# K and V from unnormalised tokens, and the adaLN pieces on TensorE and row-wise on VectorE

**Profile.** How to read it: one execution, slowest core, us unless ns; L and a number is a source line. 1 busy time by engine, 2 the same in 40 slices (tenths; PEclk the granted TensorE clock), 3 DMA queues, 4 the chain that set the end, 5 groups by cost and what they waited for, 6 DMA issues and landing times.

```text
span 604.1 us, 8994 instructions; the slowest of 8 cores (592.2 to 604.1 us)
## 1 busy us (share of the span) xinstructions
PE 537.5 (89%) x3382; PEld 464.8 (77%) x3382; DVE 428.5 (71%) x753; ACT 267.5 (44%) x566; POOL 245.2 (41%) x174
## 2 busy tenths in 40 slices
PE   3996787998899997776999899999989979999996
PEld 1655566896788865454998899999889978999995
DVE  1867588899487689789128655556455768899985
ACT  2124443377906575454226344333436443433345
POOL 0014443167545567465014243333331594544430
PEclk9988777788688898798979999999999899999999
DMA  8999970123031568817759999999999905998930
GB/s 242 327 317 305 320 266 0 41 71 139 1 140 70 178 231 284 293 34 264 285 196 330 348 336 332 345 345 346 335 344 334 312 2 208 311 322 321 317 124 36
DMA packets 21467, 141.22 MB, mean 234 GB/s; under 512 B 1824, under 2 KB 7984, under 8 KB 8752
## 3 DMA queue, kind: packets, MB, share of 16 engines
q1 hardware_dynamic: 21392, 140.65, 68.6%
q10 hardware_dynamic: 32, 0.00, 0.0%
HBM read 140.11 MB, written 0.52 MB: 233 GB/s over the span
## 4 chain that ended last, share of the span: by engine, by line
DVE 41%; PE 32%; DMA 15%; ACT 6%; issue 5%; POOL 1%; SPq 0%; DVEq 0%; ACTq 0%
DMA ada<-ada_dram 11%; DVE accd L789 8%; PE ps L1202 6%; DVE w_lo L1007 5%; PE ps L1175 5%; PE ps L1361 5%; DMA slot<-ffn_dram 4%; DVE xall L825 4%; DVE gt L1023 4%; PE ps L1315 3%; DVE cv L1015 3%; PE ps L1096 2%; PE ps L1234 2%; DVE dacc L953 2%; PE ps L1370 2%
## 5 line engine op out<-in xcount | busy, mean ns | idle before, releaser
L1361 PE MATMUL ps<-h,slot 128*128 128x147 f32 (+1 forms) x1408 | 178.1, 284 | 3.5 <-DVE cv L1016 2.0
L1361 PEld LDWEIGHTS ps<-h,slot 128*128 128x128 f32 x1408 | 174.2, 192 | 6.2 <-issue 2.8
L419 POOL TENSOR_TENSOR ada<-ada 128x512 f32<-128x512 f32 x72 | 96.3, 1338 | 120.8 <-ACT ada L611 115.4
L611 ACT ACTIVATE ada<-ada,csil 128x256 f32<-128x256 f32 x192 | 80.6, 496 | 7.0 <-DMA ada<-ada_dram 5.6
L789 DVE SCALAR_TENSOR_TENSOR accd<-ada,csil,accd 128x256 f32<-128x256 f32 x132 | 81.4, 680 | 0.0
L515 POOL TENSOR_TENSOR slot<-slot,gate_rows 128x1024 f32<-128x1024 f32 x22 | 54.9, 2507 | 42.5 <-DMA slot<-ffn_dram 41.9
L727 ACT ACTIVATE sg<-cv 128x145 f32<-128x145 f32 (+1 forms) x44 | 14.0, 318 | 124.4 <-DVE cv L1016 124.4
L1175 PE MATMUL ps<-xall,wk 128*128 128x256 f32 x160 | 49.5, 478 | 15.4 <-DVE xall L825 15.4
L1015 DVE SCALAR_TENSOR_TENSOR cv<-ps,cst,cu 128x145 f32<-128x145 f32 (+1 forms) x88 | 31.1, 353 | 44.1 <-ACT cu L721 44.1
L1175 PEld LDWEIGHTS ps<-xall,wk 128*128 128x128 f32 x160 | 38.8, 246 | 27.0 <-DVE xall L825 16.4
L1370 PE MATMUL ps<-gt,slot 128*128 128x145 f32 x352 | 47.7, 289 | 6.2 <-DVE gt L1027 5.8
(11 more groups left out here) (166 smaller groups left out, 875.5 us busy)
## 6 DMA issues: line engine op xcount, KB each, us to landing
slot<-ffn_dram SPq DMA_DIRECT2D x44, 1536.0 KB, 12.0
ada<-ada_dram SPq DMA_DIRECT2D x48, 1024.0 KB, 11.9
xall<-xk_dram SPq DMA_DIRECT2D x5, 1024.0 KB, 16.9
wq<-wq_dram SPq DMA_DIRECT2D x1, 4096.0 KB, 20.7
wo<-wo_dram SPq DMA_DIRECT2D x2, 2048.0 KB, 10.5
tab<-tab_dram SPq DMA_DIRECT2D x1, 1280.0 KB, 16.0
wk<-wk_dram SPq DMA_DIRECT2D x1, 1024.0 KB, 14.3
wv<-wv_dram SPq DMA_DIRECT2D x1, 1024.0 KB, 23.0
```

The costliest lines, as they stand in the source:

```text
L419: pool.tensor_tensor(w[:, 0:2, :], w[:, 0:2, :], w[:, k:k + 2, :], ALU.add).then_inc(pool_step, 1)
L611: act.activation(w[:, k, :], w[:, k, :], ACT.Copy, scale=csil[:, k:k + 1]).then_inc(ada_mul, 1)
L1361: mm = pe.matmul(ps[:, 2 * (g % 2) + z, 0:w], slot[g % NS][:, c:c + P], h[:, k, a:b], start=k == 0, stop=k == FT - 1)
```

**Timings so far.**

- time, median of 3 runs: 629.77 us (622.51 to 630.07)
- span of the profiled execution, slowest core (core 3): 604.1 us
- spans of all cores: 592.2 to 604.1 us
- TensorE matmul busy: 537.5 us, 89%
- VectorE / ScalarE / GpSimd busy: 428.5 / 267.5 / 245.2 us
- HBM read: 140.11 MB, 233 GB/s over the span

**Reference program.**

```python
def rmsnorm(x, g):
    y = x * rsqrt(mean(x * x, axis=-1) + EPS)
    return y * g
def modulation(vec, w, b):                 # six pieces of 1024
    return split(silu(vec) @ w + b, 6)
sh1, sc1, g1, sh2, sc2, g2 = modulation(c, ada_w[i], ada_b[i])
csh1, csc1, ... = modulation(c_ctx, ada_w[i], ada_b[i])
hx = rmsnorm(x, norm_w[i, 0]) * (1 + sc1) + sh1
hc = rmsnorm(xc, norm_w[i, 0]) * (1 + csc1) + csh1
# layer 0: q, k, v = h @ wqkv; per-head rmsnorm of q and k; rotary on the latents;
#          softmax(q k / 8) v over context and latent keys; @ wo
# layer 1: centred pooling of windows 2, 4, 8, 16, one 256 x 256 matrix per group
x = x + g1 * mixer(hx)
x = x + g2 * conv_ffn(rmsnorm(x, norm_w[i, 1]) * (1 + sc2) + sh2)   # 1024 -> 2 x 2816 -> 1024
# at the end rmsnorm(x, final_norm)
```

**Change tried.** Keys and values are now computed from tokens that are only multiplied by (1 + scale) x norm weight. The factor 1/rms of a token is applied afterwards: to the keys when they are taken out of PSUM (`key_out`), to the values as a per-partition factor (`rcol`, `values_out`). What the shift gives, shift @ wk and shift @ wv, is computed once (`bias_rows`, `bias_cols`) and added. So the scale pieces (units 4 to 7) are loaded and summed first, each with a quarter of token block 0 and of wk; the shift pieces follow. Only the core's own 147 columns are normalised as before, on GpSimd. Blocks 0 to 3 of values are computed among the keys instead of after the queries.

24 units are summed by TensorE. The stationary operand is 32 columns wide (`cpad`), and the eight tiles go to four groups of 32 output partitions in turn; four units can share one accumulation and one copy. Eight units go over ScalarE and GpSimd, all in the stage of the maxima. The last 16 come with output features on partitions and are summed by VectorE in FFN 0, two operations of 1024 elements each, with an accumulated output that lands in `mod`. Dummy matmuls are gone everywhere (`WARM` is zero). Two transfers are split, and one of 0.5 MB (`csb`, silu is taken of it on the core) is added.

```diff
-        WARM = (22, 6, 0, 0)
+        WARM = (0, 0, 0)
+        Q_GROUP = [8, 9, 10, 11]
+        V_UNIT = [3, 3, 5, 5, 7, 7, 9, 9]
+        S_AT = [(1, 2, 3, 4), (6, 7, 8, 9), (14, 15, 16, 17)]
+        F_AT = [i + 1 for i in range(NF)]
...
+            for i, u in enumerate(SCALE):
                 unit(u)
+                sp.dma_start(xall[:, 2 * i:2 * i + 2, 0:XW], ...).then_inc(x0_in[i], 16)
+                sp.dma_start(wk[:, 2 * i:2 * i + 2, :], wk_d[:, 2 * i:2 * i + 2, :]).then_inc(wk_in[i], 16)
+            sp.dma_start(wv[:, :, :], wv_d[:, :, :]).then_inc(wv_in, 16)
             tokens(1)
+            for u in SHIFT:
+                unit(u)
...
                 if g >= NS - 1 and left:
                     unit(left.pop(0))
-                    if g % 3 == 0 and left:
-                        unit(left.pop(0))
...
+            def x_scaled(b):
+                dve.wait_ge(xsq_ready, 4 + b)
+                for k in range(MD):
+                    ii = dve.tensor_scalar(xall[:, k, c0:c0 + w], xall[:, k, c0:c0 + w], nA01[:, k, 0:1], None, ALU.mult)
+            def key_out(b):
+                dve.wait_ge(kq_ps, b + 1)
+                dve.wait_ge(xrb_ready, b + 1)
+                dve.tensor_tensor(kg[b % 2]..., ps[:, b % 2, :]..., rbx[b % 2]..., ALU.mult).then_inc(kq_ev, 1)
+            def values_out(q):
+                for t in range(2 * q, 2 * q + 2):
+                    ii = dve.scalar_tensor_tensor(vt[:, t, :], ps[:, v_bank(q), ...], rcol[:, t:t + 1], bvb[:, z, :], ALU.mult, ALU.add)
...
+            def unit(u):
+                w = ada[u % NA][:, :, :].rearrange("p k n -> p (k n)")
+                dve.wait_ge(*ada_here(u))
+                link(dve.scalar_tensor_tensor(prod[:, :], w[:, 0:D], 1.0, csb[:, :], ALU.mult, ALU.mult, accum_out=mod[:, 2 * u:2 * u + 1]))
+                dve.scalar_tensor_tensor(prod[:, :], w[:, D:2 * D], 1.0, csb[:, :], ALU.mult, ALU.mult, accum_out=mod[:, 2 * u + 1:2 * u + 2]).then_inc(ada_dve, 1)
...
+            def unit_rows(g, i):
+                for q in range(2):
+                    for j in range(4):
+                        k = 4 * q + j
+                        mm = pe.matmul(ps[QR * j:QR * (j + 1), rows_bank(g), 0:AU], cpad[:, k, 6 - 2 * i:6 - 2 * i + QR], w[:, k, :],
+                                       start=i == 0 and q == 0, stop=i == n - 1 and q == 1, skip_group_check=True)
+                mm.then_inc(ada_pe, 1)
...
                 for i, at_ in enumerate(S_AT):
+                    if s in at_:
+                        unit_rows(R_S + i, at_.index(s))
```

More of the change, by code:

```diff
@@ L243, in trunk @@
-        MODB = 5 * 4
-        MODC = NU - 2 * NA
-        FIRST_F = next(EARLY + i for i, w in enumerate(LATE) if w[1] == "f")
-        GAP_SUMS = (range(MODB, FIRST_F), range(MODC, NU))
-        SUM_AT = []
-        for e, st, p0, p1 in LATE:
-            SUM_AT.append(max([STAGE["v"] + FIRST_MX - 1, STAGE[st] + p1 + LAG[st]] + SUM_AT[-1:]))
-        def sums_at(stage, place):
-            return [EARLY + i for i, p in enumerate(SUM_AT) if p == STAGE[stage] + place and all(EARLY + i not in r for r in GAP_SUMS)]
@@ L498, in _ @@
             norm(0)
-            for u in LATE_AP:
-                if LATE[u - EARLY][1] == "f":
-                    unit(u)
             norm(1)
@@ new lines, in _ @@
+            x_rstd(4)
+            x_rstd(5)
+            rstd_of(3)
+            act.wait_ge(sh_ready, 1)
+            act.wait_ge(xo_mul, 2)
+            for k in range(MD, FT):
+                v = xall[:, k, NKEY:NX]
+                ii = act.activation(v, v, ACT.Identity, bias=shpad[:, k, 0:1], scale=nA01[:, k, 0:1])
+            ii.then_inc(xo_act, 1)
+            key_biased(4)
+            rstd_of(4)
+            for b in range(NKB, NB):
+                query_copied(b)
+                rstd_of(b)
@@ L927, in _ @@
                     query_rest(1)
-                if z:
-                    for u, k0, k1 in parts("D", "v", t):
-                        unit(u, 0, k0, k1)
+                if z and t % 2:
+                    values_out(t // 2)
             def o_normed(jp):
@@ new lines, in _ @@
+            pe.wait_ge(init, 1)
+            pe.wait_ge(cpad_ready, 1)
+            pe.wait_ge(cst_in, 16)
+            for i in range(4):
+                unit_rows(i, 0)
+                if i:
+                    first_keys(i - 1)
+                keep_warm(X_BANK, WARM[0])
+                rows_sum(i)
+            first_keys(3)
+            values(0)
+            x_sums(0)
+            values(1)
+            project(1, 0)
+            unit_rows(R_SHIFT, 0)
+            x_sums(1)
+            project(1, 1)
@@ new lines, in _ @@
+            for i in range(1, 4):
+                unit_rows(R_SHIFT, i)
+            rows_sum(R_SHIFT)
+            values(2, range(0, FT // 2))
+            bias_rows()
+            values(2, range(FT // 2, FT))
+            bias_cols()
+            values(3)
+            pe.wait_ge(bk_ready, 1)
+            pe.wait_ge(bv_ready, 1)
+            head_sums(0)
+            project(2, 0)
+            x_sums(2)
+            head_sums(1)
+            project(2, 1)
+            project(3, 0)
+            x_sums(3)
@@ L1206, in max_row @@
+            head_sums(2)
+            project(3, 1)
+            x_sums(4)
+            project(4, 0)
+            x_sums(5)
+            head_sums(3)
+            project(4, 1)
+            for b in range(NKB, NB):
+                project(b, 0)
+                head_sums(b - 1)
+                project(b, 1)
+                unit_rows(R_Q, Q_AT.index(b - NKB))
+            values(4)
+            head_sums(NB - 1)
+            rows_sum(R_Q)
+            max_rows = 0
             def max_row(j):
```

710 lines of the change are left out of this document (368 added, 342 removed).

**Effect.** New time over old: 0.945, so faster.

The changed kernel took 598.58 us (median of 4 runs, 590.97 to 606.41) against 627.89 us of the kernel before (4 runs, 622.51 to 630.07) on one chip. The two medians are of all runs; the ratio, 0.945 with a 95% interval of 0.934 to 0.956 (4.4 to 6.6% faster), is formed from the runs in the faster of two states alone, of the changed kernel 596.07 and 590.97. The forecast was 608.0, range 590 to 627.

A forecast was written before the change was run, and what follows sets the result against it. TensorE was taken as held by transfers, then by VectorE's `xall`, slow beside GpSimd; FFN 0 bound by TensorE. Gains 16 + 4 - 5 + 7 = 22 took 629.8 to 607.8, rounded 608; range 590 to 627.

The forecast's parts named there:

- The base: Whole kernel: the median, 629.77 us, lies 25.7 above the slowest core's 604.1, carried over unchanged.
- Part A: Up to the maxima: block 0 projected at 31 us instead of 55, first maxima matmul at 150 instead of 166; gain 16.
- rival 4: Keys: VectorE and ScalarE bound them as before, only the earlier start counts; gain there 8, time 616; chance 0.13.
- The reading of L825: Before the keys: VectorE's L825 is slow because GpSimd works beside it, five operations taking 6.41 us.
- Part B: Maxima: ten half tiles of values instead of twelve, each 4 matmuls shorter in sum by 2.1; gain 4, attention at 188.
- Part C: Attention: 12 TensorE units at 1.5 us added, VectorE waits and sums removed, some late starts; loss 5, output projection at 274.
- The wait for the second units: Attention: the second four units may come 2 us late because SyncE cannot fill a buffer GpSimd has not read.
- the late exponential: Start of attention: four units of products ahead of ScalarE's last two rows of maxima make the exponential some 4 us late.
- Part D: FFN 0 and later: 19 sums of 0.36 us go, stalls partly go, transfers add 2 to 8 us; net gain 7.
- rival 3: FFN 0 and attention's second units: DMA bounds them, the FFN 0 gain goes and 8 us come; 623; chance 0.12.
- Rival 1: TensorE's units: they run four abreast at 0.9 us each and nothing is late; 11 us less, 597; chance 0.2.
- The dummies: TensorE before the keys: removing the dummy matmuls costs nothing, each piece still ending before the next lands.

The follow-up runs named there:

- experiment 2: Both kernels rerun unaltered for their traces: the changed kernel 619.0 us against 641.6 of before (ratio 0.965); the kernel before, in its own rerun, 636.1 us.
- Experiment 5: Changed kernel with ScalarE's units earlier (605.4 us), second key rest later (613.9), both plus spread feed-forward pieces (612.2), or both plus ScalarE's copies for the first maxima reordered (605.3).

**Why the prediction was right, and where it was not.**

The time lies in the range and within 1.6% of 608. The path to it was less good than the number: two errors of opposite sign met, and that they did is luck.

- **The base.** Missed. "I carry that over unchanged" took 25.7 us for a constant. It was 1.8 us and, for the rest, the low stretches of clock in other executions. The forecast of the path was 22, shown are 10 to 14; the other 9 to 19 us of the fall go with the clock, by what experiment 2 shows, and no part of the prediction forecast them.
- **Part A.** Right in size. The forecast of 150 was made from core 3, which had a low stretch at the queries; six such cores of the changed kernel start the maxima at 148.2 to 151.0, mean 149.5, and ten of before at 165.8: 16.3 us. The first keys are done at 35.5 on core 5, not 31, because each piece waits a little for its transfer and the last one 3.6 us for VectorE; the stages behind it made that good. Key blocks 0 and 3 waited 3.6 and 2.9 us for VectorE on core 5, the others less: rival 4 did not come. The reading of L825, that it is slow beside GpSimd, holds. With GpSimd idle, five such operations take a quarter of the 6.41 us of rows 5 (timeline of DVE, core 3 of before):

```profile
44.84 1.70 DVE L825 TENSOR_SCALAR xall<-xall,nA,modc 128x256 f32<-128x256 f32 x5
```

- **Part B.** The step that failed. "Now ten, each 4 matmuls shorter" counted fewer half tiles as less work, but the 20 maxima are the same, over ten half tiles instead of twelve, and only a value tile left. And the filler between queries and maxima had gone: the prediction saw the tail "that before was hidden by values" and charged it to the start, but not the low clock and the waits behind it. Forecast -4, measured +9.8; on cores with a low stretch at the queries, as the core 3 of the forecast, +6.3 (42.5 to 48.8), and the first score at 197.8 against the 188 forecast (mean of four cores). Experiment 5 shows that 5.4 us of the wait can be had back, and that VectorE's maxima and then the transfers of attention take its place.
- **Part C.** The sum came near, +4.2 against +5, but its terms did not. A unit is 1.07 us, not 1.5, so 12 of them are 12.8 us and not 18. The wait for the second units was 4.4 to 6.6 us against 2, the late exponential 4.2 against 4. TensorE waits 7 to 9 us in attention in all, before 11 to 16. The output projection was put at 274, where the terms give 272.7 (287.7 - 16 - 4 + 5).
- **Part D.** Right in size: -7.3 between the two cores, -8.4 between the means, against -7. The first feed-forward is TensorE's until block 11 and the DMA engines' in most blocks behind it. By its own mark of 10 us of waiting for `ada`, rival 3's mechanism is there (25.5 us). But it costs 9.1 us of what could have been won and took none of what before had, since the stalls of before went with it.
- **Rival 1** named the unit correctly (0.9, measured 1.07), and gave 597 for it "and nothing is late". Something was late by 14 us, in part B. That 598.6 is near its number is chance, since 9 to 19 us of the fall are not in the path; the 10 to 14 us of the path alone give 616 to 620.
- **The dummies** cost nothing: borne out by the times, from both sides.

**What to carry to other kernels.**

A block of work is also a cover: before moving it forward, ask which copies on another engine it hid, and let the first consumer's wait and the clock after that wait stand in the sum. Read the spans of all cores of several executions before taking a difference between the profile and the median for a constant; on eight cores the slowest one's clock is part of the time. Where the DMA share was 0.99, moving bytes within the stage brought nothing. Compare several cores of each kernel, not the best of each: attention looked unchanged on one pair and was 4 us longer on the means.

**What was not expected of the hardware.**

- Two matmuls in a row to the same 32 columns cost a unit nothing (1.09 us against 1.07), as long as four groups are used within its eight; all eight in one group cost 3.64.
- The granted clock has long stretches at 0.81 beside its levels of 1.2 and 2.4 GHz, and neighbouring cores share them: in the unaltered changed kernel's later trace cores 6 and 7 hold it at 510 to 560 us, cores 4 and 5 beside them are at 1.00. The Trainium skill, "TensorE: Matmul & The Clock Gate", in its note on a peak-current limiter, gives 13/16, 0.8125, for the whole die. The number agrees; here two cores of a die hold it without the other two. That current is the cause was not shown by any run.
- A stretch at 0.81 costs a feed-forward some 15 us, more than the whole path gain of this change.
- VectorE's operation on 128x256 (L825) takes 0.39 us with GpSimd idle and 1.45 with GpSimd at work beside it (core 3 of before, means of 13 and 17).
